# Decoder layer on 8 cores: the triangular solve's rows spread by two fp32r passes, with the recurrence's order and banks changed

## The chip, the cores and the metric

The kernel runs on the 8 cores of one Trainium2 chip. Each core computes 64 of the 512 tokens. The time is device microseconds of the slowest core.

## What is computed

One hybrid decoder layer, batch 1, 512 tokens, model width 1024, all in float32:

```
h = rms_norm(x); proj = h @ w_in
A: gated DeltaNet, 4 heads of 128, chunks of 64 tokens:
   lower = strict_tril((beta*k) @ k.T * decay); t_inv = inv(I + lower)
   u = t_inv @ vb; w = t_inv @ (kb * exp(gc))
   per chunk: v_new = u - w @ state; o = q_dec @ state + a_qk @ v_new
              state = state * g_last + k_dec.T @ v_new
B: stick-breaking attention; C: softmax attention into 256 memory tokens
mix = sum_i sigmoid(gate_i) * (branch_i @ w_br_i); x += mix @ w_o
x += square(relu(rms_norm(x) @ w_up)) @ w_down
```

## The kernel before, in words

Each core computes keys and values of the whole context, and the rest for its own 64 tokens. All weights come from HBM as a stream of 77 units of 1 MB, in a fixed order, into 16 slots of on-chip memory. SyncE issues one load after another (`load`, L585); each waits until the unit that was in its slot before has been used up, so a load that has to wait holds back all behind it. A program (L444 to L457) gives the slots out ahead of time by the order in which the units are used up.

TensorE's work is a hand-written order, `make_timeline` (L172). Each stage of the weight stream is cut into "dense" pieces of about 1 to 2 us (`Plan`, L27), and these are laid as filler between the short dependent steps of the DeltaNet branch: `FILLER` (L157) is the sequence of filler, `FILLED` (L162) says how many of it go ahead of each step. ScalarE and VectorE walk the same order and take their share of each step, and evacuate the dense banks. An engine works strictly in this order.

The steps around the change, in order:

- `gdn_gram` (t = 0 to 3, two chunks each; VectorE from L1639): decay factors and Gram matrices of the chunks, masked by `chunk_tri` and multiplied into `g_lower`; the 16x16 diagonal blocks are folded into `blocks`.
- `spread` and `solve_rows` (TensorE L965, ScalarE L1271, VectorE L1675): each of the 16 rows of all blocks is spread over its block's partitions by a matmul with a matrix of zeros and ones (`spread`, L523). 16 fp32 matmuls of 128x256 fill four PSUM banks in turn, two rows each. ScalarE and VectorE alternate in copying the eight bank loads out.
- `solve` (VectorE L1682): substitution, 15 rows, two operations each.
- `inv_T`, `inv_X`, `inv_P`: the inverse of the 64x64 blocks by joining smaller ones; `gdn_kT`, `gdn_vT`: keys and values by token, through bank `pa[3]`.
- `gdn_uw`, then for each chunk c of 2: `gdn_read(t,c)`, the read of the state; `gdn_update(t,c)`, whose product VectorE adds to the state (L1730). Between them stand the inverse's steps for t + 1. The product goes to the two banks `added` (L512): `pa[2]` and `att[1]`. As `inv_P` writes `pa[2]`, it waits at L1001 until the state has been added.
- `gdn_out` and `gdn_oT`: the norm of the branch's output and its transposition; then `br_gdn`, the mix, `wo`, and the MLP's `up` and `down` stages, which use a unit of 1 MB in 1.7 us of TensorE.

Of the kernel before, what the change touches and what calls it, by code (L numbers as in the profile page):

```python
# [10 lines left out]
P = 128  # L11
H, DH, CHUNK = 4, 128, 64
# [14 lines left out]
class Plan:  # L27


    def __init__(self, d_model, seq, n_mem, d_ff):  # L30
# [24 lines left out]
        self.own_stage("br_mem", 2, H, 1)  # L55
# [91 lines left out]
    def pieces_of(self, name):  # L147
# [11 lines left out]
          "z", "z", "z", "z", "sb_out", "own_gram", "gate_sb", "gate_sb", "q_sums", "gate_sb", "q_norms"] + \  # L159
    ["gate_sb"] * 5 + ["gate_gdn"] * 8 + ["br_sb"] * 4  # L160
# [11 lines left out]
def make_timeline(plan):  # L172
# [98 lines left out]
    for t in range(TT):  # L271
        steps.append(("gdn_uw", t))
        ahead = [[("inv_T", t + 1)], [("inv_X", t + 1, 0)], [("inv_P", t + 1, 0), ("gdn_kT", t + 1)],
# [14 lines left out]
    dense_to("br_mem")  # L288
# [16 lines left out]
def hybrid_layer_core(nc, plan, x, x_T, mem, mem_T, params, consts, stream, out):  # L305
# [10 lines left out]
    with ctx:  # L316
# [14 lines left out]
        PAD = 4 * CONV  # L331
        mixers = sb("mixers", [P, PAD + MIXER_ROWS * UW])
# [131 lines left out]
        def unit_ap(u, kts):  # L464
# [9 lines left out]
            sb_after sb_summed sb_arg sb_weights sb_att y_ready o_sb_copied sb_oT o_sb spread_made row_bank_0 row_bank_1 blocks_ready  # L474
# [37 lines left out]
        added = [pa[2][:, 0:2 * DH].rearrange("p (b d) -> p b d", b=2), att[1][:, 0:2 * DH].rearrange("p (b d) -> p b d", b=2)]  # L512
# [10 lines left out]
        spread = [heads_of(slab_T[:, i, :]) for i in range(BLOCK // H)]  # L523
# [118 lines left out]
        def _(pe):  # L642
# [157 lines left out]
            for what, *i in TIMELINE:  # L800
# [164 lines left out]
                elif what == "solve_rows":  # L965

                    pe.wait_ge(S["blocks_ready"], TT)
                    pe.wait_ge(S["spread_made"], len(spread))
                    for n in range(BLOCK // 2):
                        if n >= 4:  # L970
                            pe.wait_ge(S[f"row_bank_{n % 2}"], n // 2 - 1)
                        for r in range(2):
                            row = 2 * n + r
                            ins = pe.matmul(pa[n % 4][:, r * 256:(r + 1) * 256], spread[row // 4][:, row % 4, :], blocks,  # L974
                                            start=True, stop=True)
                        ins.then_inc(S["spread"], 1)
# [18 lines left out]
                elif what == "inv_P":  # L995
# [3 lines left out]
                    if n == 0:  # L999
                        if t:  # L1000
                            pe.wait_ge(S["g_state"], 2 * t - 1)  # L1001
# [49 lines left out]
                elif what == "gdn_update":  # L1051
                    t, c = i
                    pe.wait_ge(S["g_vnew"], 2 * t + c + 1)
                    if (t, c) != (TT - 1, 1):
                        if t + 1 < TT:

                            pe.wait_ge(S["inv_T_ready"], 2 * (t + 1) + c + 1)
                        if t + c == 0:
                            pe.wait_ge(S["q_norms"], 1)
                        for b in range(2):  # L1060
# [46 lines left out]
        def _(act):  # L1107
# [85 lines left out]
            for what, *i in TIMELINE:  # L1193
# [77 lines left out]
                elif what == "solve_rows":  # L1271
                    for n in range(0, BLOCK // 2, 2):
# [578 lines left out]
```

## Time and profile before

| what | value |
|---|---|
| time, median of 3 runs | 344.36 us (343.13 to 345.38) |
| the profiled execution's own time | 343.34 us |
| its span, slowest core (core 2) | 341.5 us |
| spans of the 8 cores | 338.9 to 341.5 us |
| TensorE matmul busy | 308.6 us, 90% |
| VectorE busy | 165.0 us, 48% |
| ScalarE busy | 102.5 us, 30% |
| moved from and to HBM | 88.08 MB, mean 258 GB/s |

The span runs from the first to the last instruction of a core; the time is 1.8 us more. PE is TensorE's matmuls, PEld its weight loads, DVE VectorE, ACT ScalarE, SPq SyncE's DMA issues. L974 is line 974 of the kernel before. In rows of instructions an fp32 matmul stands as two records, an fp32r matmul as one.

### The profile page before, as it was taken

The numbers are of one execution on the slowest core, as the hardware profiler recorded it, in microseconds if no ns is written. First come the engines' busy times: TensorE is split into PE (matmuls) and PEld (weight loads), VectorE is DVE, ScalarE is ACT, GpSimd is POOL, SyncE is SP. The second block draws the span as 40 slices with busy tenths as digits, with TensorE's granted clock in tenths as the row PEclk, the third lists the DMA queues.
The fourth block names the chain that finished last, engine by engine and source line by source line (L and its number), as shares of the span: only waits on it lengthen the run. The fifth ranks groups of instructions, "written<-read, shape, count | busy, mean of one in ns | idle before, by whom it ended". The sixth has DMA issues, their size and how long they took to land.

```text
span 341.5 us, 5327 instructions; the slowest of 8 cores (338.9 to 341.5 us)
## 1 busy us (share of the span) xinstructions
PE 308.6 (90%) x2182; PEld 188.1 (55%) x2182; DVE 165.0 (48%) x413; ACT 102.5 (30%) x186; POOL 0.2 (0%) x4
## 2 busy tenths in 40 slices
PE   0999999899999989989999997888987899999974
PEld 0788876466555766668887555555532333333321
DVE  1553236685889687985667445363343111010100
ACT  3556702718442583333531220212210001010100
POOL 0000000000000000000000000000000000000000
PEclk9999999999999999999999999999998999999999
DMA  7999993163769999279228999985269999999992
GB/s 137 333 292 333 336 357 111 35 219 117 244 214 278 335 347 332 97 248 282 88 81 281 317 329 338 343 289 186 87 243 314 320 340 337 348 337 344 340 347 60
DMA packets 14088, 88.08 MB, mean 258 GB/s; under 512 B 1648, under 2 KB 1648, under 8 KB 4720
## 3 DMA queue, kind: packets, MB, share of 16 engines
q1 hardware_dynamic: 14064, 87.75, 77.1%
q8 instruction: 17, 0.28, 0.3%
q14 instruction: 7, 0.06, 0.1%
HBM read 87.48 MB, written 0.26 MB: 257 GB/s over the span
## 4 chain that ended last, share of the span: by engine, by line
PE 65%; DVE 18%; DMA 11%; issue 3%; ACT 2%; SPq 0%; DVEq 0%; ACTq 0%
PE dense L761 18%; DMA ring<-in_stream 11%; PE dense L645 6%; PE dense L647 6%; PE dense L646 6%; PE mixer L778 4%; PE dense L663 2%; PE mixer L761 2%; PE mixer L974 2%; PE dense L722 2%; PE dense L710 2%; DVE w_lo L1456 2%; PE mixer L790 1%; DVE slab_G L1688 1%; DVE slab_G L1689 1%
## 5 line engine op out<-in xcount | busy, mean ns | idle before, releaser
L645 PE MATMUL dense<-hT,w_hi 128*128 128x512 f32 x88 | 35.4, 402 | 1.4 <-DVE mixers L1394 1.4
L646 PE MATMUL dense<-hT,w_hi 128*128 128x512 f32 x88 | 34.3, 390 | 0.0
L647 PE MATMUL dense<-hT,w_lo 128*128 128x512 f32 x88 | 34.3, 390 | 0.0
L1456 DVE TENSOR_TENSOR w_lo<-ring,w_hi 128x1024 fp32r<-128x1024 f32 x15 | 18.4, 1223 | 22.0 <-ACT w_hi L1137 21.9
L761 PE MATMUL dense<-late_ring,slab_G 128*64 128x512 f32 x120 | 27.0, 594 | 0.3 <-DVE slab_G L1748 0.3
L761 PE MATMUL dense<-mixers,slab_G 128*64 128x512 f32 x96 | 22.6, 595 | 2.0 <-DMA mixers<-in_stream 2.0
L645 PEld LDWEIGHTS dense<-hT,w_hi 128*128 128x128 f32 x88 | 16.5, 188 | 9.9 <-issue 4.3
L1137 ACT ACTIVATE w_hi<-ring 128x1024 fp32r<-128x1024 f32 (+1 forms) x16 | 16.0, 1007 | 9.2 <-DMA ring<-in_stream 6.9
L647 PEld LDWEIGHTS dense<-hT,w_lo 128*128 128x128 f32 x88 | 16.5, 188 | 3.6
L646 PEld LDWEIGHTS dense<-hT,w_hi 128*128 128x128 f32 x88 | 16.5, 188 | 3.5 <-issue 0.2
L778 PE MATMUL mixer<-slab_G 64*64 64x64 f32 x320 | 12.8, 222 | 6.2 <-DVE conv_kv L1694 3.1
L1539 DVE SCALAR_TENSOR_TENSOR conv_kv<-mixers,small,conv_kv 128x512 f32<-128x512 f32 x24 | 17.6, 749 | 0.6
L761 PEld LDWEIGHTS dense<-late_ring,slab_G 128*64 128x64 f32 x120 | 8.7, 137 | 16.4 <-issue 16.4
L761 PE MATMUL dense<-ring,slab_G 128*64 128x512 f32 x72 | 17.2, 599 | 0.6 <-DMA ring<-in_stream 0.6
L778 PEld LDWEIGHTS mixer<-slab_G 64*64 64x64 f32 x320 | 10.8, 134 | 11.2 <-issue 10.3
L761 PEld LDWEIGHTS dense<-mixers,slab_G 128*64 128x64 f32 x96 | 6.7, 137 | 15.8 <-issue 12.1
L663 PE MATMUL dense<-hT,w_hi 128*128 128x512 f32 x16 | 6.1, 542 | 8.4 <-ACT w_hi L1126 8.4
L1759 DVE COPY slab_G<-mixer 128x256 f32<-128x256 f32 x4 | 1.7, 425 | 24.5 <-PE mixer L1103 24.5
L761 PE MATMUL mixer<-ring,h_own 128*64 128x512 f32 x56 | 13.5, 602 | 0.0
L645 PE MATMUL dense<-w_hi,memT 128*128 128x512 f32 x32 | 13.4, 419 | 0.0
L646 PE MATMUL dense<-w_lo,memT 128*128 128x512 f32 x32 | 12.6, 395 | 0.0
L647 PE MATMUL dense<-w_hi,memT 128*128 128x512 f32 x32 | 12.6, 395 | 0.0
(292 smaller groups left out, 491.4 us busy)
## 6 DMA issues: line engine op xcount, KB each, us to landing
ring<-in_stream SPq DMA_DIRECT2D x30, 1024.0 KB, 10.5
late_ring<-in_stream SPq DMA_DIRECT2D x25, 1024.0 KB, 14.0
mixers<-in_stream SPq DMA_DIRECT2D x17, 1024.0 KB, 12.2
ring<-in_stream SPq DMA_DIRECT2D x4, 512.0 KB, 11.0
slab_G<-in_x SPq DMA_DIRECT2D x2, 1024.0 KB, 19.8
mixers<-in_x_T SPq DMA_DIRECT2D x3, 512.0 KB, 9.7
mixers<-in_mem_T SPq DMA_DIRECT2D x1, 1024.0 KB, 24.0
slab_G<-in_mem SPq DMA_DIRECT2D x1, 1024.0 KB, 26.7
```

Source lines behind the costliest of these rows:

```text
L645: pe.matmul(dst, lhs[0], rhs[0], start=first, stop=False)
L646: pe.matmul(dst, lhs[0], rhs[1], start=False, stop=False)
L647: return pe.matmul(dst, lhs[1], rhs[0], start=False, stop=last)
L663: ins = pe.matmul(banks[j][:, :], w[:, j * P:(j + 1) * P], a, start=k + part == 0, stop=False)
L710: ins = pe.matmul(bank[0:QIN, :], h_own[:, kt, :], unit_ap(p["units"][0], p["kts"])[:, k, :], start=kt == 0, stop=kt == KT - 1)
L722: ins = pe.matmul(bank[:, m % 2 * QW:(m % 2 + 1) * QW], tokens, sb_att[:, j, :], start=j == 0, stop=j == TT - 1)
L761: ins = pe.matmul(bank[half_rows(half), 0:n], a, w[:, k, half * n:(half + 1) * n], start=first, stop=last)
L778: ins = pe.matmul(dst[r, n, :], lhs[r, n, :], rhs[r, n, :], start=True, stop=True)
L974: ins = pe.matmul(pa[n % 4][:, r * 256:(r + 1) * 256], spread[row // 4][:, row % 4, :], blocks, start=True, stop=True)
L1137: act.activation(high, raw, ACT.Copy).then_inc(S["high"], 1)
L1456: dve.tensor_tensor(low, raw, high.bitcast(F32), ALU.subtract).then_inc(S["low"], 1)
L1539: ins = dve.scalar_tensor_tensor(out=y, in0=earlier, scalar=conv_c[:, CONV - 1 - tap, H + c:H + c + 1], in1=y, op0=ALU.mult, op1=ALU.add)
```

## The change

- The rows are spread by fp32r matmuls. ScalarE rounds `blocks` to `blocks_hi` (fp32r), VectorE subtracts to get the rest, `blocks_lo`; each row is two passes with the same matrix of zeros and ones, accumulated in PSUM. The matrices lie in the same memory as before, typed fp32r.
- ScalarE alone copies the eight bank loads out, and `solve` waits for the copies two rows at a time.
- In `gdn_gram` the four multiplications by the norm with the mask are one without the mask; the mask is applied once, at `own_gram`, for the core's own two tiles.
- `gdn_update` writes to `att[0]` and `att[1]`; two waits go (the one at L1001, and one for `inv_T_ready`), one for `o_sb` is added. `gdn_kT(t+1)` now stands ahead of `inv_P(t+1,0)`.
- The filler order: four dense pieces (`osb`, `z`) move from the time of the solve to behind `inv_T(0)`; the gate stages follow three pieces later; `br_sb`'s last two and three of `br_mem`'s four smaller pieces stand between the last update and `gdn_oT`, the fourth behind it.

```
-        self.own_stage("br_mem", 2, H, 1)
+        self.own_stage("br_mem", 2, H, 1, parts=2)
...
-          "z", "z", "z", "z", "sb_out", "own_gram", "gate_sb", "gate_sb", "q_sums", "gate_sb", "q_norms"] + \
-    ["gate_sb"] * 5 + ["gate_gdn"] * 8 + ["br_sb"] * 4
+          "z", "own_gram", "z", "sb_out", "z", "q_sums", "z", "q_norms"] + ["gate_sb"] * 8 + ["gate_gdn"] * 8 + ["br_sb"] * 2
...
-    1, 0, 8, 1, 1, 1, 2, 1, 2,
+    1, 0, 4, 1, 1, 1, 2, 2, 2,
...
-    1, 1, 1, 0, 2,
+    1, 1, 1, 1, 2,
...
-        ahead = [[("inv_T", t + 1)], [("inv_X", t + 1, 0)], [("inv_P", t + 1, 0), ("gdn_kT", t + 1)],
+        ahead = [[("inv_T", t + 1)], [("inv_X", t + 1, 0)], [("gdn_kT", t + 1), ("inv_P", t + 1, 0)],
...
-    dense_to("br_mem")
+    dense(plan.pieces_of("br_mem")[-1] - placed[0])
...
+        exact = passing("exact", [P, PAD + 5 * UW], F32R)
...
-        added = [pa[2][:, 0:2 * DH].rearrange("p (b d) -> p b d", b=2), att[1][:, 0:2 * DH].rearrange("p (b d) -> p b d", b=2)]
+        added = [p[:, 0:2 * DH].rearrange("p (b d) -> p b d", b=2) for p in att]
...
-        spread = [heads_of(slab_T[:, i, :]) for i in range(BLOCK // H)]
+        spread = [heads_of(exact[:, PAD + i * UW:PAD + (i + 1) * UW]) for i in range(BLOCK // H)]
+        blocks_hi, blocks_lo = (exact[:, PAD + 4 * UW + i * 256:PAD + 4 * UW + (i + 1) * 256] for i in range(2))
...  (TensorE, solve_rows)
-                    pe.wait_ge(S["blocks_ready"], TT)
                     pe.wait_ge(S["spread_made"], len(spread))
+                    pe.wait_ge(S["blocks_split"], 1)
                     for n in range(BLOCK // 2):
                         if n >= 4:
-                            pe.wait_ge(S[f"row_bank_{n % 2}"], n // 2 - 1)
+                            pe.wait_ge(S["rows_copied"], n - 3)
                         for r in range(2):
                             row = 2 * n + r
-                            ins = pe.matmul(pa[n % 4][:, r * 256:(r + 1) * 256], spread[row // 4][:, row % 4, :], blocks,
-                                            start=True, stop=True)
+                            out_row = pa[n % 4][:, r * 256:(r + 1) * 256]
+                            pe.matmul(out_row, spread[row // 4][:, row % 4, :], blocks_hi, start=True, stop=False)
+                            ins = pe.matmul(out_row, spread[row // 4][:, row % 4, :], blocks_lo, start=False, stop=True)
...  (TensorE, inv_P and gdn_update)
-                        if t:
-                            pe.wait_ge(S["g_state"], 2 * t - 1)
...
-                        if t + 1 < TT:
-
-                            pe.wait_ge(S["inv_T_ready"], 2 * (t + 1) + c + 1)
                         if t + c == 0:
                             pe.wait_ge(S["q_norms"], 1)
+                            pe.wait_ge(S["o_sb"], 1)
...  (ScalarE, solve_rows)
-                    for n in range(0, BLOCK // 2, 2):
+                    act.wait_ge(S["blocks_ready"], TT)
+                    act.activation(blocks_hi, slab_G[:, 14, 0:256], ACT.Copy).then_inc(S["blocks_high"], 1)
+                    for n in range(BLOCK // 2):
...  (VectorE, gdn_gram, own_gram, solve_rows, solve)
-                    for h in range(H):
-                        ins = dve.scalar_tensor_tensor(out=g_decayed[:, h, :], in0=g_decayed[:, h, :],
-                                                       scalar=k_norm[:, t, h:h + 1], in1=chunk_tri, op0=ALU.mult, op1=ALU.mult)
-                    link(ins)
+                    link(dve.tensor_tensor(g_decayed, g_decayed, per_head(k_norm[:, t, :], CHUNK), ALU.mult))
...
+                    own = g_decayed[:, 2:4, :]
+                    link(dve.tensor_tensor(own, own, chunk_tri.unsqueeze(1).to_broadcast([P, 2, CHUNK]), ALU.mult))
...
-                    dve.tensor_copy(solved, block_eye.unsqueeze(1).to_broadcast([P, TH, BLOCK]))
-                    for n in range(1, BLOCK // 2, 2):
-                        dve.wait_ge(S["spread"], n + 1)
-                        link(dve.tensor_copy(block_rows[:, 2 * n:2 * n + 2, :],
-                                             pa[n % 4][:, :].rearrange("p (a n) -> p a n", a=2)))
-                        dve.sem_inc(S["row_bank_1"], 1)
+                    dve.wait_ge(S["blocks_high"], 1)
+                    dve.tensor_tensor(blocks_lo, slab_G[:, 14, 0:256], blocks_hi.bitcast(F32), ALU.subtract).then_inc(S["blocks_split"], 1)
+                    link(dve.tensor_copy(solved, block_eye.unsqueeze(1).to_broadcast([P, TH, BLOCK])))
...
-                    dve.wait_ge(S["row_bank_0"], BLOCK // 4)
                     for r in range(BLOCK - 1):
+                        if r % 2 == 0:
+                            dve.wait_ge(S["rows_copied"], r // 2 + 1)
```

## Rows read from the trace of the kernel before

**Rows 1.** The chain of waits, core 2, its last pieces: start us, us, what
```profile
305.30 30.12 DMA ring<-in_stream
...
335.46 1.96 PE dense L761 x8
```

**Rows 2.** Windows of core 2: stretch, length, busy of PE, PEld, DVE, ACT, POOL, PEclk, DMA share, GB/s
```profile
230.00:245.00 15.00, 13.10 (x188) 8.64 (x186) 5.86 (x12) 3.18 (x8) 0.00 (x0) 1.00 0.39 142
...
260.00:275.00 15.00, 13.14 (x55) 4.40 (x52) 2.36 (x6) 0.77 (x2) 0.00 (x0) 0.89 1.00 303
```

**Rows 3.** Timeline of SyncE's issues, core 2, first and last of the late loads
```profile
234.93 0.33 SPq L594 DMA_DIRECT2D ring<-in_stream  x1
...
253.09 0.33 SPq L594 DMA_DIRECT2D mixers<-in_stream  x1
255.54 2.04 SPq L594 DMA_DIRECT2D late_ring<-in_stream  x2
```

**Rows 4.** Timeline of core 2, the solve: start, us, engine, line, tiles, [idle before <-releaser]
```profile
167.65 0.84 ACT L1167 ACTIVATE late_ring<-dense,small 128x256 f32<-128x256 f32 x2 [0.82 <-PE dense L722]
167.87 7.17 PE L974 MATMUL mixer<-slab_G,mixers 128*128 128x256 f32 x32 [0.26 <-DVEq L1666]
...
169.04 0.60 ACT L1274 ACTIVATE slab_G<-mixer 128x512 f32<-128x512 f32 x1 [0.55 <-PE mixer L974]
...
175.92 0.41 DVE L1688 TENSOR_TENSOR slab_G<-slab_G 128x240 f32<-128x240 f32 x1
...
180.60 1.97 PE L735 MATMUL dense<-ring,late_ring 128*64 128x128 f32 x32
...
184.14 1.90 PE L761 MATMUL dense<-late_ring,h_own 128*64 128x256 f32 x16
...
185.75 0.42 DVE L1703 TENSOR_TENSOR slab_G<-slab_G,const 128x256 f32<-128x256 f32 x1
...
186.23 0.68 PE L784 MATMUL mixer<-const,slab_G 64*64 64x64 f32 x16 [0.19 <-DVE slab_G L1703]
```

**Rows 5.** Timeline of TensorE, core 2: fp32r matmuls of 512 columns, then fp32 of 64
```profile
108.64 0.40 PE L645 MATMUL dense<-w_hi,memT 128*128 128x512 f32 x1
...
108.88 0.40 PE L646 MATMUL dense<-w_lo,memT 128*128 128x512 f32 x1
...
109.35 3.68 PE L884 MATMUL dense<-q_T,mixers 128*128 128x64 f32 x32
```

**Rows 6.** Timeline of core 2: VectorE's masked factors of one `gdn_gram`
```profile
147.46 0.87 DVE L1652 SCALAR_TENSOR_TENSOR slab_G<-slab_G,small,const 128x64 f32<-128x64 f32 x4 [0.48 <-ACT slab_G L1318]
148.37 0.42 DVE L1656 TENSOR_TENSOR slab_G<-slab_G,mixer 128x256 f32<-128x256 f32 x1
```

**Rows 7.** Timeline of core 2, first round of the recurrence
```profile
198.60 1.11 PE L1024 MATMUL mixer<-slab_G 64*128 64x64 f32 x16
...
204.72 0.37 PE L1063 MATMUL mixer<-slab_G,conv_kv 64*128 64x128 f32 x1
...
206.45 1.15 PE L778 MATMUL mixer<-slab_G 64*64 64x64 f32 x32 [1.01 <-DVE slab_G L1730]
...
209.66 0.68 PE L778 MATMUL mixer<-slab_G 64*64 64x64 f32 x16 [0.89 <-DVE conv_kv L1694]
...
211.28 0.37 PE L1063 MATMUL mixer<-slab_G,conv_kv 64*128 64x128 f32 x1
```

**Rows 8.** Timeline of TensorE, core 2: end of the recurrence and `br_gdn`
```profile
246.30 1.08 PE L761 MATMUL dense<-ring,o_T_sb 128*64 128x512 f32 x4
...
259.49 3.09 PE L761 MATMUL dense<-ring,o_T_gdn 128*64 128x512 f32 x8 [0.72 <-ACT o_T_gdn L1343]
262.29 2.54 PE L761 MATMUL dense<-late_ring,o_T_gdn 128*64 128x512 f32 x8
```

**Rows 9.** Windows of core 0, near its end
```profile
325.00:328.00 3.00, 1.84 (x8) 0.39 (x8) 0.00 (x0) 0.00 (x0) 0.00 (x0) 1.00 0.98 341
328.00:331.00 3.00, 1.94 (x8) 0.48 (x8) 0.00 (x0) 0.00 (x0) 0.00 (x0) 1.00 1.01 344
```

More of the change, by code:

```diff
@@ L473, in hybrid_layer_core @@
             factors_ready rk_ready q_scaled q_T_done q_T_ready sb_scored sb_scaled sb_abs sb_exp sb_ln sb_sp
-            sb_after sb_summed sb_arg sb_weights sb_att y_ready o_sb_copied sb_oT o_sb spread_made row_bank_0 row_bank_1 blocks_ready
+            sb_after sb_summed sb_arg sb_weights sb_att y_ready o_sb_copied sb_oT o_sb spread_made rows_copied blocks_high blocks_split blocks_ready
             mem_scored mem_max mem_exp mem_prob mem_T_done mem_probs_T mem_oT o_mem z_tanh g_bcast g_grams
@@ L1271, in _ @@
                 elif what == "solve_rows":
-                    for n in range(0, BLOCK // 2, 2):
+                    act.wait_ge(S["blocks_ready"], TT)
+                    act.activation(blocks_hi, slab_G[:, 14, 0:256], ACT.Copy).then_inc(S["blocks_high"], 1)
+                    for n in range(BLOCK // 2):
                         act.wait_ge(S["spread"], n + 1)
                         act.activation(block_rows[:, 2 * n:2 * n + 2, :], pa[n % 4][:, :].rearrange("p (a n) -> p a n", a=2),
-                                       ACT.Copy).then_inc(S["row_bank_0"], 1)
+                                       ACT.Copy).then_inc(S["rows_copied"], 1)
                 elif what == "q_T":
@@ L1668, in _ @@
                     dve.wait_ge(S["own_gram"], 1)
-                    dve.tensor_tensor(g_at, g_decayed[:, 2:4, :],
+                    own = g_decayed[:, 2:4, :]
+                    link(dve.tensor_tensor(own, own, chunk_tri.unsqueeze(1).to_broadcast([P, 2, CHUNK]), ALU.mult))
+                    dve.tensor_tensor(g_at, own,
                                       att[1][:, QW:QW + 2 * TOK].rearrange("p (h t) -> p h t", h=2), ALU.mult)\
```

## The prediction

> **What bounds the kernel now.** I read the chain of waits from its end. The last thing TensorE waits for is the last unit of the weight stream: issued at 305.30, landed at 335.42, and one piece of TensorE and the output follow, 6.1 us to the end of the span at 341.5 [rows 1]. So I asked since when the stream has been running without a pause. The windows show the DMA engines 39% busy in 230 to 245 us and 100% busy from 260 us on [rows 2]. In the first of these all 16 slots are full, and each load waits for the gate piece that uses up a unit; from about 254 us the DMA never catches up again. From the load issued at 253.09 there are 25 loads to the last landing at 335.42: 3.29 us for each, with the first one's latency and the short idle after it [rows 3]. So the time is set by when the slots come free between 230 and 255 us, and that is set by TensorE's way through the solve and the recurrence. From the load of 234.93 on there are 28 (units 49 to 76). This one waits for the piece `gate_gdn` 5 (the sixth of eight), and the change must be judged by when that piece and those behind it are done.
>
> **The front, up to the solve.** `gdn_gram` loses four operations of 0.87 us in all and gains one of the size of the next row, 0.42: 0.45 saved per t [rows 6]. At t = 1 ScalarE waits behind it for the first factors and TensorE for ScalarE, so I carry 0.45 from t = 0 into TensorE's time; at t = 1 to 3 TensorE's filler covers it, and I cost it at nothing. At `own_gram` one added product of 128x128 lies beside filler.
>
> **solve_rows.** Before, TensorE starts at 167.87 and is followed by the last copy; the solve's first operation starts at 175.92, 8.05 us later [rows 4]. After, more stands ahead of the start: ScalarE must first evacuate the filler piece (0.84 from 167.65, so to 168.5, less the 0.45: 168.05) [rows 4], then make `blocks_hi` (256 columns, 0.42), and VectorE makes `blocks_lo` (0.42 like the row of [rows 6]); with the gaps TensorE starts at 169.0, 1.1 later than before, having idled for 1.8. The first bank then takes four fp32r passes of 256 columns. The trace has no such pass. From below: 512 columns are issued 0.24 us apart [rows 5], so 256 columns take 0.12; the 32 weight loads with 64 columns take 3.68 us, 0.115 each [rows 5], so weight loads allow the same. From above: 0.24 each, if a pass costs what the double one costs; and 0.45, if it costs what an fp32 matmul of 256 columns costs now (7.17 us for 16) [rows 4]. I take 0.125, since both near rows say so. First bank done 0.5 later; before, the copy started 0.27 after the bank's own time (1.17 less 0.9) [rows 4]; copy 0.60. The solve starts at 169.0 + 0.5 + 0.27 + 0.6 + 0.06 = 170.4, **5.5 us earlier**. It takes 9.83 us as now (175.92 to 185.75), since ScalarE delivers two rows per 0.63 us and the solve uses two in 0.5 to 1.7; I add 0.2 for eight waits. `inv_T(0)` starts at 180.95 against 186.23: **-5.3**. TensorE's own way: it leaves `solve_rows` at about 172.8 (ScalarE's four copies bound it), then 5.6 of filler (175.0 to 180.60) [rows 4], so to 178.5; it idles for 2.4 us.
>
> **Behind inv_T(0).** Two `osb` pieces of 1.77 (180.60 to 184.14) [rows 4] come in here; of `z` and gate pieces five instead of six stand before `gdn_uw(0)` (-0.95); the idle times in this stretch, 0.66, are covered by the new filler. From `inv_T(0)` to `gdn_uw(0)` it was 12.37 (186.23 to 198.60) [rows 4, 7] and is 14.2. `gdn_uw(0)` comes at 195.15: **-3.45**.
>
> **The recurrence.** From `gdn_update(t,0)` to `gdn_update(t,1)` it takes 6.56 us (204.72 to 211.28), with TensorE idle for 1.01 before `inv_P`, waiting for the state, and for 0.89 before `inv_X`, waiting for VectorE's scaled keys [rows 7]. After, the product takes 0.45, `gdn_kT` 0.6 and `inv_P` 1.15 without a wait, to 2.2; VectorE adds until 1.6, scales the keys until 2.95 (two operations of 0.68) and then subtracts for `inv_P` until 3.4. That subtraction, which stood before the keys, is now late next: `inv_X` starts at 3.45 instead of 4.94, and 1.6 us of `inv_X` and filler follow. Each round is **1.5 shorter**; three rounds (t = 0, 1, 2) 4.5. The other half of a round is TensorE-bound and stays. The bounds are 0.9 (only the idle at L1001 goes, less what slips to `inv_X`) and 1.9 (both idle times go). The wait for `o_sb` was fulfilled long before. All in all TensorE is 3.45 + 4.5 = 7.95 earlier at the same filler position.
>
> **But the filler is not at the same position.** The gate pieces stand three further back. `gate_gdn` 5 takes the place that `br_sb` 0 has now, which starts at 246.30 and ends at about 247.15 [rows 8]; after the change that is 239.2, while now its unit is free at 234.93 [rows 3]. So the slots come free later than now in most of the recurrence, where the DMA is idle 60% of the time or was catching up, and earlier from `gate_gdn` 7 on (241.9 against 244.3, then 244.5 and 246.8 against 248.7 and 253.1). From 239.2 on a slot comes free every 3 us or faster, so the stream is busy from there. The sum: 239.2 + 28 x 3.29 = 331.3 for the last landing, against 335.42: **-4.1 us**. TensorE arrives at `br_gdn` about 7 us earlier, and its half clock there (0.89 of full speed granted over 260 to 275 [rows 2]; 5.4 us for two units that otherwise take 3.5 [rows 8]) may go, but this gains nothing: in the MLP TensorE uses a unit in 1.7 us, half of a landing's 3.29. By an estimate it needs unit 49 at 273, 28 us after its landing, and gives back some 1.4 us of this per unit, transpositions included; so it waits for data in about the last seven of the 28.
>
> The sum against the profiled execution: span 341.5 - 4.1 = 337.4, its own time 343.34 - 4.1 = 339.2. That execution is 1.0 below the median shown, so **340.2 us** for the median.
>
> **A rule against it.** Core 0, whose last units are paced by the DMA already, has TensorE busy for 1.84 and 1.94 of 3 us in two windows, and the granted clock there is 1.00 [rows 9], the 2.4 GHz level. After the change this lasts for some 22 us. The Trainium skill, "TensorE: Matmul & The Clock Gate", section "HAM oscillation — how this bites in real kernels", says that where a tile's matmuls are shorter than the wait for the next tile's data, the engine is throttled in the wait and every tile starts cold. By it the tail would run at 1.2 GHz in part; these two windows speak against it at this ratio. It is a rival below, priced from rows.
>
> **Rivals.**
> 1. *Half clock in the new gaps* (the 1.8 us before `solve_rows`, the 2.4 us before `inv_T(0)`), on any one core, as the slowest counts. For it: core 2 lost its clock behind two gaps of TensorE before `br_gdn` [rows 2, 8]. Against: core 0 kept it through gaps of over 1 us [rows 9]. Price as there, 5.4 less 3.5: 1.9. Everything behind shifts: -4.1 + 1.9 = -2.2, 342.2.
> 2. *Half clock in the tail.* A unit would take TensorE 3.5 to 3.9 instead of 1.9, more than a landing's 3.3, so the last piece is 2 late: 342.2. Against: [rows 9].
> 3. *The round shortens by 0.9 only*, as VectorE's new order delays `inv_X`: 1.8 lost, 342.0.
> 4. *The stream runs faster.* The 303 GB/s of 260 to 275 [rows 2] are not the rule of the later stretches; at 3.15 per load all in all the landing is at 327.4: -8, 336.3 at most; I count 337.5 for half of it.
> 5. *Slower: short fp32r passes cost as much as fp32 matmuls.* 32 x 0.45 = 14.4 us on TensorE, which is on the path as soon as a pass takes more than 0.2 us ((180.95 - 5.6 - 169.0) / 32). `inv_T(0)` would come at 189.0, 8 later than forecast, and the stream with it: 340.2 + 8.0 = **348.2**, slower by 3.9. From 0.33 us per pass on (0.2 plus 4.1 / 32) the change loses. Against it: the 512-column passes [rows 5].
> 6. *It doesn't do what it says*: the passes are quick, but TensorE's weight loads, twice as many as rows, or ScalarE's copies pace it, and VectorE's solve starts no earlier than now. Then the 5.3 are gone, and -4.1 + 5.3 makes 345.6. That a copy takes ScalarE 0.60 speaks against it [rows 4].
>
> **Chances.** Forecast (337.7 to 341.3) 0.55; rival 1 0.16; rival 2 0.08; rival 3 0.08; rival 4 0.05; rivals 5 and 6 0.08. Own range of the forecast: the round's bounds give -1.2 and +1.8, the DMA's pace +-1. A measurement of this kernel tells about 1% (3.4 us) from no change: faster is below 340.9. Most of the forecast's case and rival 4 lie there, 0.58; the rest of it and rivals 1 to 3 within 1%, 0.35; slower 0.07. Range 337.3 to 343.8; both sides of it leave out about 0.1 each.
>
> **What would show it.** `solve_rows` in 32 records 0.12 to 0.13 apart within a bank, eight copies on ScalarE, TensorE waiting for ScalarE between banks; `solve` beginning about 170.4, `inv_T(0)` about 181 behind an idle TensorE of 2 to 2.5 us; 5.0 to 5.1 us from `gdn_update(t,0)` to `(t,1)`, with a wait of 0.8 at `inv_X` for VectorE's subtraction; the load of unit 49 issued about 239 and the DMA full from there; last landing about 331; TensorE waiting for data before each of its last seven or so units, at full clock. Wrong if passes are over 0.2 us, if the granted clock falls behind the gaps at 167 or 178 us, or if unit 49 is issued after 242.

## The result, and the profile after

| | before | after |
|---|---|---|
| time, median of 7 runs each | 343.13 us (342.37 to 345.38) | 339.76 us (338.74 to 342.0) |
| ratio, 95% interval | | 0.9893 (0.9864 to 0.9922) |
| the profiled execution's own time | 343.34 us | 339.76 us |
| its span, slowest core | 341.5 us (core 2) | 338.0 us (core 5) |
| spans of the 8 cores | 338.9 to 341.5 us | 333.9 to 338.0 us |
| TensorE matmul busy | 308.6 us | 305.5 us |

The time was predicted at 340.2 us and is 339.76; the ratio's interval lies below 1, so the change is faster, by about 1.1%. The prediction started from 344.36 us, the median of three runs; over seven runs the kernel before has 343.13, so the gain is 3.4 us where 4.1 was forecast. The experiments further down ran in a later session, in which pairs of cores often had a granted clock of 0.81 for 75 to 160 us of an execution (core 2 of e9 over 270 to 330 us, for example), so they are compared by the mean span of the cores whose mean clock was 0.985 or more.

The slowest core is now core 5, and most rows below are of it. The chain of waits ends as in [rows 1], one piece of TensorE behind the last unit of the stream, which lands at 331.88:

```profile
299.78 32.11 DMA ring<-in_stream
331.93 1.96 PE dense L762 x8
```

The timeline of core 5 from the end of `gdn_gram` to `gdn_uw(0)`, the counterpart of [rows 4]:

```profile
168.01 0.84 ACT L1165 ACTIVATE late_ring<-dense,small 128x256 f32<-128x256 f32 x2 [0.81 <-PE dense L723]
168.98 0.42 ACT L1271 ACTIVATE exact<-slab_G 128x256 fp32r<-128x256 f32 x1
...
169.43 0.42 DVE L1676 TENSOR_TENSOR exact<-slab_G,exact 128x256 fp32r<-128x256 f32 x1 [0.70 <-ACT exact L1271]
...
170.00 0.35 PE L976 MATMUL mixer<-exact 128*128 128x256 f32 x1 [2.02 <-DVE exact L1676]
170.19 0.28 PE L977 MATMUL mixer<-exact 128*128 128x256 f32 x1
170.31 0.28 PE L976 MATMUL mixer<-exact 128*128 128x256 f32 x1
...
170.74 4.03 ACT L1274 ACTIVATE slab_G<-mixer 128x512 f32<-128x512 f32 x8 [1.35 <-PE mixer L977]
...
171.45 0.41 DVE L1685 TENSOR_TENSOR slab_G<-slab_G 128x240 f32<-128x240 f32 x1 [1.40 <-ACT slab_G L1274]
...
173.89 0.60 PE L920 MATMUL dense<-const,mixers 128*128 128x128 f32 x4
...
181.85 0.95 PE L785 MATMUL mixer<-const,slab_G 64*64 64x64 f32 x16 [2.17 <-DVE slab_G L1700]
182.74 3.30 PE L736 MATMUL dense<-ring,late_ring 128*64 128x128 f32 x32
...
197.86 1.11 PE L1024 MATMUL mixer<-slab_G 64*128 64x64 f32 x16
```

Three things are to be seen. The passes are 0.12 us apart, 32 of them in 3.9 us (170.00 to 173.89) where the 16 fp32 matmuls took 7.2. TensorE idles twice, for 2.02 us ahead of `solve_rows` and for 2.17 us ahead of `inv_T(0)`. And the piece L736 behind the second gap takes 3.30 us where the same piece took 1.97 [rows 4]. The windows of core 5 say why (columns as in [rows 2]): the granted clock is 0.50, its lower level of 1.2 GHz, right behind the gap, and it is full again in the tail.

```profile
175.00:181.00 6.00, 4.68 (x30) 4.20 (x28) 5.20 (x21) 1.48 (x4) 0.00 (x0) 1.00 0.82 255
181.00:183.00 2.00, 1.15 (x18) 1.03 (x20) 1.40 (x5) 0.15 (x1) 0.00 (x0) 0.77 0.99 401
183.00:185.00 2.00, 2.00 (x22) 2.00 (x22) 0.00 (x0) 0.23 (x1) 0.00 (x0) 0.50 0.98 352
185.00:187.00 2.00, 2.00 (x26) 1.66 (x24) 0.34 (x1) 0.00 (x0) 0.00 (x0) 0.87 0.17 70
305.00:333.00 28.00, 22.10 (x100) 6.58 (x98) 1.54 (x3) 1.36 (x3) 0.00 (x0) 1.00 0.90 314
```

The first round of the recurrence and its end on core 5, the counterpart of [rows 7, 8]. From `gdn_update(0,0)` to `gdn_update(0,1)` it is 4.79 us instead of 6.56; `inv_P` waits for nothing, `inv_X` for 0.20. The two units of `br_gdn` take 3.60 us instead of 5.4, at full clock.

```profile
204.10 0.72 PE L1061 MATMUL dense<-slab_G,conv_kv 64*128 64x128 f32 x8
204.75 0.66 PE L791 MATMUL mixer<-const,conv_kv 128*128 128x128 f32 x4
205.33 1.15 PE L779 MATMUL mixer<-slab_G 64*64 64x64 f32 x32
...
207.27 0.68 PE L779 MATMUL mixer<-slab_G 64*64 64x64 f32 x16 [0.20 <-DVE slab_G L1712]
...
208.89 0.71 PE L1061 MATMUL dense<-slab_G,conv_kv 64*128 64x128 f32 x8
...
253.61 3.60 PE L762 MATMUL dense<-late_ring,o_T_gdn 128*64 128x512 f32 x16
```

SyncE's issues, core 5; the load of unit 49 is the first row (on core 2 it is at 240.01), and the next ones follow at most 3 us apart, where in the kernel before core 5 had 9.4 us between this load and the next (234.22 and 243.63):

```profile
241.47 0.33 SPq L595 DMA_DIRECT2D ring<-in_stream  x1
244.42 0.33 SPq L595 DMA_DIRECT2D mixers<-in_stream  x1
...
249.59 0.33 SPq L595 DMA_DIRECT2D mixers<-in_stream  x1
251.31 6.27 SPq L595 DMA_DIRECT2D late_ring<-in_stream  x4
```

TensorE on core 5 in the tail: a wait for data ahead of each of the last seven pieces, 5.9 us in all (first and last of the seven).

```profile
314.20 1.94 PE L762 MATMUL dense<-late_ring,slab_G 128*64 128x512 f32 x8 [0.38 <-DMA late_ring<-in_stream]
...
331.93 1.94 PE L762 MATMUL dense<-ring,slab_G 128*64 128x512 f32 x8 [0.52 <-DMA ring<-in_stream]
```

### The profile page after: what moved, and what is told of

It is laid out like the page before. It is cut to its first block, busy times and chain, and to the rows that moved or that the text cites. A ratio compares the mean times of both kernels' runs of the same rounds, so it can differ in the third digit from the quotient of the medians.

```text
span 338.0 us, 5316 instructions; the slowest of 8 cores (333.9 to 338.0 us)
## 1 busy us (share of the span) xinstructions
PE 305.5 (90%) x2182; PEld 186.1 (55%) x2182; DVE 160.3 (47%) x399; ACT 104.0 (31%) x191; POOL 0.2 (0%) x4
## 4 chain that ended last, share of the span: by engine, by line
PE 65%; DVE 16%; DMA 11%; ACT 4%; issue 2%; SPq 0%; DVEq 0%; ACTq 0%
PE dense L762 19%; DMA ring<-in_stream 9%; PE dense L646 6%; PE dense L648 6%; PE dense L647 6%; PE dense L723 3%; PE dense L664 2%; PE mixer L779 2%; PE mixer L762 2%; PE dense L711 2%; DVE w_lo L1456 2%; DMA mixers<-in_x_T 2%; PE dense L736 2%; PE dense L1061 1%; DVE conv_kv L1539 1%
## 5 line engine op out<-in xcount | busy, mean ns | idle before, releaser
L1456 DVE TENSOR_TENSOR w_lo<-ring,w_hi 128x1024 fp32r<-128x1024 f32 x15 | 18.4, 1224 | 22.3 <-ACT w_hi L1135 22.1
L762 PE MATMUL dense<-late_ring,slab_G 128*64 128x512 f32 x112 | 25.4, 595 | 1.9 <-DMA late_ring<-in_stream 1.6
L646 PEld LDWEIGHTS dense<-hT,w_hi 128*128 128x128 f32 x88 | 16.5, 188 | 9.8 <-issue 4.4
L762 PE MATMUL dense<-ring,slab_G 128*64 128x512 f32 x80 | 19.2, 600 | 1.8 <-DMA ring<-in_stream 1.8
L648 PEld LDWEIGHTS dense<-hT,w_lo 128*128 128x128 f32 x88 | 16.5, 188 | 3.6
L647 PEld LDWEIGHTS dense<-hT,w_hi 128*128 128x128 f32 x88 | 16.5, 188 | 3.5 <-issue 0.2
L762 PEld LDWEIGHTS dense<-late_ring,slab_G 128*64 128x64 f32 x112 | 8.0, 137 | 17.5 <-issue 13.9
## 6 DMA issues: line engine op xcount, KB each, us to landing
mixers<-in_stream SPq DMA_DIRECT2D x17, 1024.0 KB, 14.2
```

The source lines that it names most:

```text
L646: pe.matmul(dst, lhs[0], rhs[0], start=first, stop=False)
L647: pe.matmul(dst, lhs[0], rhs[1], start=False, stop=False)
L648: return pe.matmul(dst, lhs[1], rhs[0], start=False, stop=last)
L762: ins = pe.matmul(bank[half_rows(half), 0:n], a, w[:, k, half * n:(half + 1) * n], start=first, stop=last)
L1456: dve.tensor_tensor(low, raw, high.bitcast(F32), ALU.subtract).then_inc(S["low"], 1)
```

## The experiments

They ran in three groups, each beside the kernel before. The table has the mean span of the cores named above, which is not the slowest core's time; the number of these cores stands in brackets, and +- is the standard error over runs.

| group | kernel | runs (cores) | mean span, us |
|---|---|---|---|
| 1 | before | 7 (32) | 340.4 +-0.3 |
| 1 | e1: fp32 rows in the changed kernel | 4 (8) | 333.6 +-0.3 |
| 1 | e2: old recurrence | 4 (22) | 341.7 +-0.2 |
| 1 | e3: 3.4 us more of TensorE in the tail | 6 (28) | 336.4 +-0.3 |
| 1 | e4: both gaps filled | 4 (20) | 335.6 +-0.2 |
| 2 | before | 13 (82) | 341.1 +-0.1 |
| 2 | e9: the changed kernel | 10 (58) | 336.7 +-0.1 |
| 2 | e8: before, with the recurrence's change alone | 6 (34) | 335.8 +-0.3 |
| 2 | e5: changed, with the old filler order | 6 (33) | 334.5 +-0.3 |
| 2 | e6: changed, with another filler order | 6 (28) | 332.3 +-0.3 |
| 3 | before | 7 (40) | 340.4 +-0.1 |
| 3 | e7: before, with the overlapped solve alone | 9 (34) | 340.1 +-0.1 |
| 3 | e10: e6 with fp32 rows | 6 (27) | 334.3 +-0.1 |
| 3 | e11: e6 again | 6 (28) | 332.0 +-0.4 |

As the changed kernel ran in group 2 only, differences from it in group 1 are uncertain by another 0.7, the step of the kernel before between the groups.

**e3: does the stream set the end?** Four fp32 matmuls of 512 columns into a free bank at `x1_norm`; nothing reads their product.

```
                     pe.matmul(pa[3][:, 0:1], fold, ss_x1, start=True, stop=True).then_inc(S["folded"], 1)
+                    for _ in range(4):
+                        pe.matmul(att[1][:, :], ident, const[:, 0:512], start=True, stop=True)
```

> The changed kernel with four added fp32 matmuls of 512 columns, about 3.4 us of TensorE, at x1_norm, whose result nothing reads. Theory (the weight stream sets the end, TensorE has waits of some 6 us before its last pieces): no more than +0.5 us, and those waits shrink by 3.4 us. Rival (TensorE's chain sets the end): +3.4.

336.4, against 336.7 for the changed kernel: 3.4 us of work cost nothing measurable (0.4 at most, if the step between the groups counts). TensorE waited less for data instead. On core 0 the changed kernel has seven waits for data, 6.1 us in all; here it has these three, 3.3 us in all:

```profile
325.59 1.94 PE L762 MATMUL dense<-mixers,slab_G 128*64 128x512 f32 x8 [1.24 <-DMA mixers<-in_stream]
329.05 1.94 PE L762 MATMUL dense<-mixers,slab_G 128*64 128x512 f32 x8 [1.52 <-DMA mixers<-in_stream]
331.52 1.94 PE L762 MATMUL dense<-ring,slab_G 128*64 128x512 f32 x8 [0.54 <-DMA ring<-in_stream]
```

So TensorE's own work behind 260 us is off the path, and what counts is when slots come free ahead of it.

**e2: the recurrence undone.** The changed kernel with the banks, the waits and the order of `gdn_kT` and `inv_P` of the kernel before.

```
-        added = [p[:, 0:2 * DH].rearrange("p (b d) -> p b d", b=2) for p in att]
+        added = [pa[2][:, 0:2 * DH].rearrange(...), att[1][:, 0:2 * DH].rearrange(...)]
...
-        ... [("gdn_kT", t + 1), ("inv_P", t + 1, 0)]
+        ... [("inv_P", t + 1, 0), ("gdn_kT", t + 1)]
```

> The changed kernel with the recurrence as before: the update goes to the mixer bank and att[1], inv_P waits for the state and stands ahead of gdn_kT. Theory: from gdn_update(t,0) to gdn_update(t,1) 6.5 us instead of 4.8, three rounds, so the load of unit 49 is issued about 5 us later than in the changed kernel and the time follows one to one: +4 to +5.3, ratio to the kernel before about 1.003. Rival (the end is set by something else, and the recurrence only fills TensorE's slack): under +1.5.

341.7: 5.0 us above the changed kernel, and above the kernel before too. The two waits of [rows 7] are back on core 3, with the same lengths:

```profile
204.37 1.15 PE L779 MATMUL mixer<-slab_G 64*64 64x64 f32 x32 [1.01 <-DVE slab_G L1731]
...
207.58 0.68 PE L779 MATMUL mixer<-slab_G 64*64 64x64 f32 x16 [0.89 <-DVE conv_kv L1695]
```

**e8: the recurrence alone, in the kernel before.** The same edit the other way round, on the kernel before.

> The kernel before with the recurrence's part alone: the update to the two dense banks, gdn_kT ahead of inv_P, the two waits gone; solve, copies, masks and filler as before. Theory A (in the kernel before TensorE is full from solve_rows to inv_T(0) and the recurrence's idle time is what the whole change takes out): 4.8 instead of 6.5 us from gdn_update(t,0) to (t,1), three rounds, 5.3 us, the load behind br_sb 3 (issued at 253.1) comes 5 earlier and the end follows by 4 to 5: spans about 335.7, as fast as the whole change or faster. Theory B (the parts add up and the solve's 5 us count): about -2 only.

335.8: 5.3 us below the kernel before, while the whole change (e9) gives 4.4. Everything else in the change is together worth nothing, or costs about 0.9. The ratio of device times is 0.987 (0.9817 to 0.9923), where e9 has 0.9941. SyncE on core 2 (in [rows 3] these loads were at 234.93, 253.09 and 255.54):

```profile
233.20 0.33 SPq L594 DMA_DIRECT2D ring<-in_stream  x1
...
249.58 0.33 SPq L594 DMA_DIRECT2D mixers<-in_stream  x1
252.03 2.04 SPq L594 DMA_DIRECT2D late_ring<-in_stream  x2
```

**e9: the changed kernel again**, for the comparisons of group 2.

> The changed kernel itself, on the chip of the three runs beside it, to compare with. Spans of undisturbed cores about 336 as before, the kernel before about 340.2.

336.7 against 341.1; the ratio of device times is 0.9941 (0.9893 to 0.9989), the sign the same. In its profiled run two cores show the price of the half clock side by side. They start `solve_rows` together (168.49 and 168.50). Core 0 goes at full clock up to `inv_T(0)` and falls behind that gap; core 5 has fallen already behind the first one, so that its passes end later, under cover of the solve, and its second gap is short. First core 0, timeline of TensorE with `inv_T(0)` and `gdn_uw(0)`:

```profile
180.35 0.68 PE L785 MATMUL mixer<-const,slab_G 64*64 64x64 f32 x16 [2.17 <-DVE slab_G L1700]
...
196.32 1.11 PE L1024 MATMUL mixer<-slab_G 64*128 64x64 f32 x16
```

Core 5, timeline of TensorE:

```profile
180.37 0.68 PE L785 MATMUL mixer<-const,slab_G 64*64 64x64 f32 x16 [0.68 <-DVE slab_G L1700]
...
194.78 1.11 PE L1024 MATMUL mixer<-slab_G 64*128 64x64 f32 x16
```

15.97 us against 14.41: falling behind the second gap costs 1.56. Unit 49 is issued at 239.93 against 238.40, and the spans are 337.8 against 335.7.

**e4: the gaps filled with idle work.** Two fp32 matmuls of 512 columns in each gap; nothing reads their product.

```
                 elif what == "solve_rows":
+                    pe.wait_ge(S["g_lower_done"], TT - 1)
+                    for _ in range(2):
+                        pe.matmul(pa[0][:, :], ident, const[:, 0:512], start=True, stop=True)
...  (and at inv_T(0) the same behind)
+                        pe.wait_ge(S["rows_copied"], BLOCK // 2)
```

> The changed kernel with two added fp32 matmuls of 512 columns, 1.7 us, in each of TensorE's two gaps, ahead of solve_rows and ahead of inv_T(0); nothing reads their result. Theory (the half clock behind these gaps costs up to 1.6 us on the cores where it falls on the filler behind inv_T(0), and such a core is the slowest): granted clock 1.000 on all cores there, 14.4 us from inv_T(0) to gdn_uw(0) on every core, time 0.5 to 1.6 us below the changed kernel. Rival (the half clock is hidden in waits): no change within 0.5 us.

335.6, 1.1 below the changed kernel, 0.4 if the step between the groups counts. The clock stayed full behind both gaps on all eight cores of the profiled run. Core 0, timeline and window:

```profile
164.62 0.58 DVE L1668 TENSOR_REDUCE slab_G<-slab_G 128x64 f32<-128x256 f32 x1
...
167.51 0.35 PE L979 MATMUL mixer<-exact 128*128 128x256 f32 x1 [0.30 <-DVE exact L1683]
166.00:190.00 24.00, 23.29 (x245) 18.24 (x243) 14.40 (x44) 8.36 (x20) 0.00 (x0) 1.00 0.65 212
```

The added matmuls delay nothing: the first pass starts 2.31 us behind the end of the last reduction, as in the changed kernel (2.32 on cores 0 and 5), and `inv_T(0)` 11.87 behind the first pass (11.85). What comes back is the half clock behind the second gap. In the changed kernel it fell there on two of eight cores in the profiled run of the result and on three of the six cores compared in e9; at 1.56 each that is 0.4 to 0.8 on average, which fits the 0.4 to 1.1 measured. The 4.2 us of gaps themselves are not won back, as the added matmuls do none of the kernel's work.

**e7: the overlapped solve alone.** The kernel before with its fp32 rows, filler and recurrence; ScalarE alone copies, and the solve starts with the first copy.

```
-                            pe.wait_ge(S[f"row_bank_{n % 2}"], n // 2 - 1)
+                            pe.wait_ge(S["rows_copied"], n - 3)
...
-                    for n in range(0, BLOCK // 2, 2):
+                    for n in range(BLOCK // 2):
...
+                        if r % 2 == 0:
+                            dve.wait_ge(S["rows_copied"], r // 2 + 1)
```

> The kernel before with its fp32 rows, its filler and its recurrence; only the copies go to ScalarE alone and the solve starts with the first of them. Theory A (in the kernel before TensorE is full between solve_rows and inv_T(0), 0.19 us idle, so the solve being earlier moves nothing): the solve starts about 5 us earlier than in the kernel before, and ends about 5 us ahead of inv_T(0), which comes no more than 0.3 us earlier; span of undisturbed cores within 0.5 us of the kernel before. Rival B (the prediction's term: what the solve gains reaches the stream): span 3 to 5 us shorter.

340.1 against 340.4: nothing. The timeline of core 2 shows the solve starting 1.9 us behind the first row instead of 8.05 [rows 4], its result ready at 179.2, and TensorE arriving at `inv_T(0)` 6 us later, without having waited:

```profile
167.05 7.17 PE L974 MATMUL mixer<-slab_G,mixers 128*128 128x256 f32 x32 [0.26 <-DVEq L1666]
...
168.93 0.41 DVE L1684 TENSOR_TENSOR slab_G<-slab_G 128x240 f32<-128x240 f32 x1 [0.74 <-ACT slab_G L1274]
...
178.74 0.43 DVE L1699 TENSOR_TENSOR slab_G<-slab_G,const 128x256 f32<-128x256 f32 x1
...
185.15 0.68 PE L784 MATMUL mixer<-const,slab_G 64*64 64x64 f32 x16
```

**e5: the old filler order.** The changed kernel with `FILLER`, `FILLED` and the parts of `br_mem` of the kernel before, so that all its filler stands ahead of `inv_T(0)` again.

> The changed kernel with the filler order of before: osb and z lie in the solve's time again, the gate stages come three pieces earlier, br_mem uncut and all of it ahead of gdn_oT. Theory A (moving the filler back only filled the wait for the solve, at the price of later free slots): inv_T(0) comes 3 us later than in the changed kernel but with no gap ahead of it, gdn_uw(0) 1 us later, the load of unit 49 is issued some 9 us earlier (about 231), and the last binding load is that behind br_sb 3 at about 245, with 24 behind it; landing about 328: spans 332 to 334. Theory B (the earlier inverse is what gains, as the prediction's sum has it): slower than the changed kernel by 1 to 3.

334.5: 2.2 below the changed kernel, so theory B is out (and theory A's 332 to 334 was missed by 0.5). The ratio of device times to the kernel before is 0.9858 (0.9704 to 1.0011), too wide to tell. On all cores TensorE arrives at `inv_T(0)` without having waited. SyncE on core 0 issues unit 49 at 228.76, where the changed kernel's core 0 issues it at 238.14; the slots behind it come free further apart, and the fourth of these loads is at 245.14 against 246.26. Unit 49 alone is therefore no measure once the order of the filler differs:

```profile
228.76 0.33 SPq L596 DMA_DIRECT2D ring<-in_stream  x1
236.40 0.33 SPq L596 DMA_DIRECT2D mixers<-in_stream  x1
```

Against e8 it differs by the fp32r passes, the overlap and `gdn_gram`'s mask, and is 1.3 below, +-0.4. What TensorE saves in `solve_rows`, 3.3, less its gap of 2.0 ahead of it is as much; that this is the cause is an argument, not a test. So the 0.9 that the rest of the change costs has two parts of opposite sign: these three gain 1.3 (e8 to e5), and the moved filler loses 2.2 (e5 to e9).

**e1: fp32 rows, overlap kept.** The changed kernel with `blocks` itself as one fp32 operand, 16 matmuls, and no split.

```
-                            pe.matmul(out_row, spread[row // 4][:, row % 4, :], blocks_hi, start=True, stop=False)
-                            ins = pe.matmul(out_row, spread[row // 4][:, row % 4, :], blocks_lo, start=False, stop=True)
+                            ins = pe.matmul(out_row, spread[row // 4][:, row % 4, :], blocks, start=True, stop=True)
```

> The changed kernel with its fp32r passes undone: 16 fp32 matmuls of 256 columns spread the rows, no high part and no rest are made; ScalarE still copies alone and the solve still starts after the first copy. Theory A (the gain at the solve is the overlap, and the split costs more ahead of the start than the quick passes give): TensorE starts some 2.0 us earlier than in the changed kernel, a bank takes 0.9 instead of 0.47, so the solve starts about 1.6 earlier; TensorE leaves after 7.2 us and is the bound for inv_T(0), about 1.0 earlier than in the changed kernel, with a gap of TensorE under 0.5 us ahead of it and no half clock. The time falls by 1 to 2.5 us against the changed kernel, ratio to the kernel before about 0.984. Theory B (the quick passes carry the gain): inv_T(0) comes 2 to 3 us later than in the changed kernel, ratio about 0.997.

333.6 on only 8 cores, some 2.4 to 3.1 below the changed kernel, somewhat more than theory A's 1 to 2.5. On core 3 both gaps are gone, and `inv_T(0)` comes 12.9 us behind the end of `gdn_gram`'s last reduction (166.46), where in the changed kernel it is 14.2 (167.68 to 181.85):

```profile
166.67 7.14 PE L976 MATMUL mixer<-slab_G,mixers 128*128 128x256 f32 x32
...
179.37 0.68 PE L785 MATMUL mixer<-const,slab_G 64*64 64x64 f32 x16
```

With this filler order the passes lose: TensorE's 3.3 us are saved into a gap, and the split stands ahead of the solve. The 1.3 us at `inv_T(0)` are only part of the 2.4 to 3.1. The half clock, which no core has here behind either step, adds 0.4 to 0.8 to it (see e4), and `gdn_gram`'s last reduction ends earlier in this profiled run, at 165.4 to 167.0 on the eight cores against 166.2 to 168.5 in e9's, which is not the edit's doing. The sign is clear, the size is not.

**e6 and e11: filler fitted to the gaps.** The changed kernel; one `ysb` piece goes ahead of `solve_rows`, both `osb` and one `z` go ahead of `inv_T(0)`, the gates stand one piece behind their place in the kernel before instead of three, and `br_sb`'s last two pieces are filler again.

```
-          "z", "own_gram", "z", "sb_out", "z", "q_sums", "z", "q_norms"] + ["gate_sb"] * 8 + ["gate_gdn"] * 8 + ["br_sb"] * 2
+          "z", "z", "sb_out", "own_gram", "z", "gate_sb", "q_sums", "gate_sb", "q_norms"] + ["gate_sb"] * 6 + ["gate_gdn"] * 8 + ["br_sb"] * 4
...
-    1, 0, 4, 1, 1, 1, 2, 2, 2,
+    2, 0, 6, 1, 1, 1, 2, 1, 2,
```

> The changed kernel with its filler laid so that both of TensorE's gaps are filled: one ysb piece ahead of solve_rows, both osb pieces and one z piece ahead of inv_T(0), six dense pieces instead of seven (two of them osb) between inv_T(0) and gdn_uw(0), the gate stages one piece behind the kernel before instead of three. Theory: the gaps at solve_rows and inv_T(0) shrink to 1.1 and under 0.5 us, no half clock there, inv_T(0) where it is in the changed kernel, gdn_uw(0) 2 us earlier, unit 49 issued 5 earlier, the end 3 to 4.5 earlier: spans about 332.5. Rival (TensorE's new idle time ahead of gdn_oT, some 2.5 us, and half clock behind it give it back): within 1 of the changed kernel.

> The kernel of e6 once more, beside the two others on one chip. Theory: span of undisturbed cores 332 us, 8 to 9 below the kernel before; device time below the kernel before by 2 to 3.5%.

332.3 and 332.0: 8.8 and 8.4 below the kernel before, 4.4 below the changed kernel. For the slowest core's time there is no ratio. Core 2 of e6, timeline: both gaps are filled, and `inv_T(0)` is still at 181.15.

```profile
168.41 0.35 PE L976 MATMUL mixer<-exact 128*128 128x256 f32 x1 [0.29 <-DVE exact L1676]
...
181.15 0.68 PE L785 MATMUL mixer<-const,slab_G 64*64 64x64 f32 x16
...
247.92 0.44 PE L1074 MATMUL mixer<-const,slab_G 128*128 128x128 f32 x2 [1.97 <-DVE slab_G L1739]
```

The wait that is left is the last row's, 1.97 ahead of `gdn_oT`. The rival's half clock did come behind it on five of eight cores (on core 2 the granted clock was 0.57 over 249 to 253 us), but the spans, 4.4 below the changed kernel, show no loss of the size that the rival gave it.

**e10: e6 with fp32 rows**, its piece ahead of `solve_rows` put behind, as no gap is there.

> e6 with the rows spread by 16 fp32 matmuls instead of 32 fp32r passes, and its one piece ahead of solve_rows put behind it, as no gap is left there. Theory A (once filler fills the gaps, what fp32r gives is TensorE's 3.3 us less in solve_rows): inv_T(0) starts about 3 us later than in e6, at 184, with the solve ended since 179 to 180; the stream's late loads and the span are 2 to 3.5 us later than e6's. Rival B (split and ScalarE's rounding cost as much as the passes save, as e1 shows with the changed kernel's filler): span within 1 us of e6 or below.

334.3 against 332.0 beside it: here the passes win 2.3. `inv_T(0)` on core 2 is at 183.48 against 181.10 in e11, 2.4 later:

```profile
165.93 7.14 PE L976 MATMUL mixer<-slab_G,mixers 128*128 128x256 f32 x32
...
183.48 0.68 PE L785 MATMUL mixer<-const,slab_G 64*64 64x64 f32 x16
```

So the sign of "fp32r instead of fp32" depends on whether TensorE has work to put in the time that it saves.

## Why the prediction held, and where it didn't

**What bounds the kernel.** Held, and shown: the stream sets the end (e3), and the freeing of slots in the recurrence sets the stream (e2, e8). That the change can be judged by the piece that unit 49 waits for held for this filler order only: in e5 unit 49 is issued 9.4 us earlier than in the changed kernel on core 0, and the gain is 2.2.

**The front.** The median core starts `solve_rows` at 168.2 instead of 167.3, 0.9 later (1.1), and has idled 2.02 (1.8). But cores 2, 4 and 5 start at 169.6 to 170.1. They have been behind since the first 24 us of the kernel. Core 5's TensorE waited 9.5 us for its first weights, against 8.2 in the kernel before, and in the first 20 us it was busy for 10.48 against 11.79 (core 6, which starts `solve_rows` at 167.78: 13.27). Core 2 started the same matmul at 23.05 that it had started at 22.19. That is probably not the change's: in e8, which has none of the front's edits, the cores start `solve_rows` as far apart, at 166.5 to 169.7. The window of core 5:

```profile
0.00:20.00 20.00, 10.48 (x35) 8.42 (x36) 8.04 (x13) 8.24 (x11) 0.20 (x4) 1.00 0.86 254
```

**solve_rows and the solve.** A pass was 0.12 (0.125). From the first pass to the solve's first operation it took 1.45 (1.4), and the solve 9.92 (10.03). `inv_T(0)` came at 179.6 to 182.0, 181.99 on core 2 (180.95), and the gap ahead of it was 2.17 where the first gap hadn't cost the clock (2.4). One detail missed: ScalarE's copies came 0.50 apart, not 0.63, and never held TensorE back; the 3.9 us that TensorE spent there were its own passes, where the sum had 3.8 bound by the copies.

**Behind inv_T(0).** 14.4 us at full clock (14.2).

**The recurrence.** Undersized: a round lost 1.8 instead of 1.5, 5.3 instead of 4.5 in three. The scaled keys were costed at 0.68 each, a row's whole duration. They start 0.61 apart, so that VectorE reaches its subtraction at 2.70 instead of 2.95 and `inv_X` starts at 3.17 instead of 3.45. Of the signs that the prediction named, the 5.0 to 5.1 us from one update to the next were 4.79, and the wait of 0.8 at `inv_X` was 0.20.

**The stream.** Unit 49 on core 2 at 240.01 (239.2), 0.8 late; 28 loads then took 3.25 each (3.29), which is 1.2 us over all of them, landing at 330.89 (331.3). Seven waits in the tail (seven).

**How far the hit is luck.** The landing on core 2 is 0.4 us from the forecast because misses cancel: the core was 0.9 late from the start, the recurrence gave 0.8 more than costed and the loads 1.2 more, and the rest of the way cost 0.7 more in small pieces. Without the late start and the half clock the change is worth more than the 4.1 us of the sum: core 0, which had neither, went from 339.8 to 334.9, -4.9. The time of the chip came out near 340.2 because the slowest of eight cores counts, and that one had both. From the median of seven runs the same sum would have given 339.0.

**Rival 1 came true, on part of the chip.** A granted clock that falls behind the gaps was one of the prediction's own signs of being wrong, and it fell. All cores but core 0 had a window at half clock near a gap of 2 us. On cores 1, 2, 3, 4 and 7 it lay in `solve_rows` and was hidden in the wait for the solve; on cores 5 and 6 it lay behind `inv_T(0)` and cost 1.6 (16.0 us to `gdn_uw(0)` instead of 14.4). The hiding needs the wait: in e5, where TensorE never waits for the solve, a fall in `solve_rows` made `inv_T(0)` come 16.5 us behind the first pass instead of 15.0. Core 6 had room for the 1.6 (338.9 to 335.2, -3.7). Core 5 had been late from the start, and with the 1.6 on top it became the slowest: 340.3 to 338.0 us, -2.3. That rival 1 said -2.2 is a coincidence in size, as it costed 1.9 for the clock and nothing for the late start; core 6, which had the clock's loss alone, shows -3.7. Core 2, late from the start but without the 1.6, went from 341.5 to 337.0, -4.5; the mean of the eight went from 340.2 to 335.7, -4.5 too. The slowest core's span, 341.5 to 338.0, is -3.5. I gave the cases separate chances as if one core stood for all; with eight, a part of each came.

**Rival 2 did not come.** In 305 to 333 us TensorE was busy for 22.1 of 28 us at a granted clock of 1.00, the 2.4 GHz level; core 0 had 19.65 of 28 and the same, and so had the other six. The Trainium skill, "TensorE: Matmul & The Clock Gate", section "HAM oscillation — how this bites in real kernels", has every tile start cold where a tile's matmuls are shorter than the wait for the next tile's data. This tail does not meet that condition, as the pieces take 1.9 us and the waits 0.2 to 1.7 over the eight cores, so the prediction took the rule too far, and the run says nothing against it. Rival 3 did not come, as the round shortened by more. Rival 4 came in part: a load took 3.23 to 3.25, between the 3.29 of the sum and its 3.15. Rivals 5 and 6 did not come: a pass took 0.12, and the solve started 1.45 behind the first pass.

**What the sum hid.** The prediction worked out one path and was right about its end, but it did not ask what each part was worth by itself. It showed -5.3 at `inv_T(0)` in bold, as if earned by the fp32r passes and the overlap. [Rows 4] had the answer: TensorE idles for only 0.19 ahead of `inv_T(0)`, so the solve was not on its path, and e7 shows the overlap to be worth nothing there. What brought `inv_T(0)` forward was the 3.3 us less of TensorE and the 5.4 us of filler moved behind it (180.60 to 186.0 in [rows 4]), and moved filler comes back: it delays the gates whose slots the stream waits for. So the recurrence gives all of the gain (e8), and the rest costs about 0.9: the passes, the overlap and the mask are worth 1.3 (e5), and moving the filler takes 2.2 back. The reading that fits is that TensorE's two gaps, 4.2 us together, outweigh the 3.3 us saved; no run separates it from the later gates. With the filler fitted (e6), the same passes and copies are worth another 4.4.

How much of e6's gain over e5 is due to which of its moved pieces was not tried.

## What to carry to other kernels

A step that ends earlier gains only if the engine behind it was waiting; where it wasn't, the gain lies in what that engine can do in the freed time, so refit the filler to the gaps before judging the change. Making a matmul stage cheaper can lose when its preparation stands on the path and the saved time turns into idle time, and win with the same code once other work fills it. Where the slowest of several cores counts, a risk that strikes each core by itself is to be priced for the worst of them.

## What the runs showed of the hardware

- In the changed kernel's profiled run a gap of 2.02 us in TensorE's work was followed by half clock on five of eight cores; their next gap was then only 0.7 to 1.1 us. Of the other three, which had a second gap of 2.17 us some 12 us later, two fell there, and core 0 went through both at 1.00. In e5, which has the first gap alone, the clock fell behind it on three of eight cores. With the gaps at 0.3 and 0.4 us (e4) it fell on none.
- In the tail (305 to 333 us) waits of 0.2 to 1.7 us for data between pieces of 1.9 us did not lower it on any core.
- fp32r passes of 256 columns over 128 rows were 0.12 us apart, with a weight load for each; fp32 matmuls of the same size took 0.45.
- ScalarE's copies of 128x512 out of PSUM, 0.60 us alone, took 4.03 for eight in a row, 0.50 each.
